# Six norms between the stages of a transformer kernel: a scratch power, an earlier split of weights, and one square on another engine

## The chip, the cores and the metric

The kernel runs as one program on one core of a Trainium2 chip. The core has five engines with queues of their own: TensorE (PE, matmuls), VectorE (DVE), ScalarE (ACT), GpSimd (POOL) and SyncE (SP, which here issues nearly all loads). They run side by side and wait for one another by semaphores. The metric is the time of one execution on the device in microseconds (us), lower is better.

## The reference

256 tokens of width 1024 in fp32 pass through one block with mixers and a mixture of experts, a final norm, and then a second block of two layers. The change lies around the norms of the second block and the norm that ends the first. The second block computes:

```
def rmsnorm(x, g):
    xf = x.astype(f32)
    y = xf * lax.rsqrt(jnp.mean(xf * xf, axis=-1, keepdims=True) + NORM_EPS)
    return (y * g.astype(f32)).astype(x.dtype)

def swiglu(x, w_in, w_out):
    gate, up = jnp.split(x @ w_in, 2, axis=-1)
    return (jax.nn.silu(gate) * up) @ w_out

for i in range(2):      # layer 0: y = dilated window attention, layer 1: y = latent attention
    x = x + 0.5 * swiglu(rmsnorm(x, norm_gains[i, 0]), ffn_w_in[i, 0], ffn_w_out[i, 0])
    x = x + attention_i(rmsnorm(x, norm_gains[i, 1]))
    x = x + 0.5 * swiglu(rmsnorm(x, norm_gains[i, 2]), ffn_w_in[i, 1], ffn_w_out[i, 1])
```

The first block ends with `rms_norm(x, norm_final)` of the tokens after its experts.

## The kernel before

The tokens lie in `X` as two tiles (t = 0, 1) of 128 rows by 1024 columns. Six phases follow the experts: FFN, dilated attention, FFN, FFN, latent attention, FFN. Each phase n = 0 to 5 is opened by `norm_and_transpose`. There ACT squares each tile of `X` with a sum over its columns (L97), POOL makes a scalar step (L109) and the power -0.5 (L111) of the sums, DVE scales the tile by it (L125), TensorE transposes the scaled tile (L137), ACT copies the transposes into `XH` (L100) and DVE computes the rest `XL` (L129). `XH` is the high part in the reduced fp32r type, `XL` what is left of the fp32 value; a product of fp32 precision is made of three fp32r matmuls, high by high, high by low and low by high.

An FFN runs over 11 x 2 chunks of weights (j = 0, 1 are two buffers). SP loads a chunk's gate and up columns into `RAW` (L169, two transfers of 512 KB) and its down rows (L172, one). ACT makes the high part `HI` of gate/up (L178) and of down (L198), DVE the low part `LO` (L189, and L183 in two halves for the very first chunk; L222 for down). TensorE does the gate/up product (L255, 48 matmuls), ACT the SiLU (L203), DVE the multiplication (L228), and TensorE the down product (L265), which accumulates in PSUM over all chunks. At the end DVE adds the result to `X` (L244). SP waits for all buffers of `RAW` to come free from the phase before, and only then loads chunk j=0 and, behind it, j=1.

The order on each engine is that of the code; every engine's queue is in order. At a transition ACT runs `first_high` (the high part of the first chunk of the next phase, j=0) ahead of the squares, and DVE runs `first_low` (the first half of its low part ahead of the scaling, the second half behind). The chunk j=1 of an FFN is split behind the norm, L178 on ACT and L189 on DVE. The dilated and latent phases have a `first_high` and `first_low` of their own (L679 and L749 on DVE).

Phase 0 is different: the norm is taken behind the experts in `experts`, where the final norm of the first block and the first norm of the second are folded together. ACT squares the two tiles of `X` and of `XNF`, which is `X` times the final norm's gain (L1980, four squares; `XNF` is made by DVE, L2085). POOL then makes two scalar steps (L1989, L1990), an addition (L1993) and one power over four columns (L1995), and DVE scales `XN` (L119) and `X` (L121). Before these, as in the other phases, ACT and DVE split the first FFN chunk.

Of the kernel before, what the change touches and what calls it, by code (L numbers as in the profile page):

```python
# [16 lines left out]
ALU = mybir.AluOpType  # L17
# [6 lines left out]
D = 1024  # L24
KT = D // 128
# [57 lines left out]

def norm_and_transpose(nc, M, n, g0, first_high, first_low):

# [17 lines left out]
    def pool():  # L103
        if n == 0:
            return
        for t in range(NT):
            r = RS[:, t:t + 1]
# [36 lines left out]
def ffn(nc, M, n_norm, f, w_in, w_out, raw_free):  # L144
# [47 lines left out]
    def act():  # L192
# [13 lines left out]

        high_parts(0, 0, first=True)
        high_parts(1, 0)
        silu(0, 0)
# [7 lines left out]
    def dve():  # L217
# [13 lines left out]

        low_parts(0, 0, first=True)
        low_parts(1, 0)
        hidden(0, 0)
# [49 lines left out]

    return sync, act, dve, pe, lambda: gu_high(0, 0), first_low

# [1355 lines left out]
def experts(nc, M, A):  # L1642
# [318 lines left out]
    def act():  # L1961
# [14 lines left out]
        for n, (x, sums) in enumerate(((M.X, M.SS), (M.XNF, M.SSB))):  # L1976
            for t in range(NT):
                a.wait_ge(s.fin, 1 + n * (1 + t))
                a.wait_ge(M.mix.sq, 4 + NT + 2 * n + t)
                a.activation(M.JUNK, x[:, t], ACT.Square, scale=D ** -0.5,  # L1980
                             accum_out=sums[:, t:t + 1]).then_inc(M.mix.sq, 1)

    def pool():
# [7 lines left out]
        p.wait_ge(M.mix.rs, 6)  # L1991
        p.wait_ge(M.mix.sq, 4 + 3 * NT)
        p.tensor_tensor(M.RSB[:, NT:2 * NT], M.RSB[:, NT:2 * NT], M.SSB[:, 0:NT], ALU.add).then_inc(M.mix.rs, 1)  # L1993
# [3 lines left out]
    def dve():  # L1997
# [86 lines left out]
        for t in range(NT):  # L2084
            v.tensor_tensor(M.XNF[:, t], M.X[:, t], M.NFR, ALU.mult).then_inc(s.fin, 1)  # L2085
        for part in range(2):
            M.first_low(part)
# [35 lines left out]
def program(nc, A, out):  # L2123

    with ExitStack() as c:
# [195 lines left out]
        before = [after_experts]  # L2321
        for n, kind in enumerate(("ffn", "dilated", "ffn", "ffn", "latent", "ffn")):
            if kind == "ffn":
                sync, act, dve, pe, high, low = ffn(nc, M, n, n_ffn, A["ffn_w_in"][n_ffn // 2, n_ffn % 2], A["ffn_w_out"][n_ffn // 2, n_ffn % 2],
# [141 lines left out]
```

## Time and profile before

| what | value |
| --- | --- |
| three runs | 1951.84, 1954.29 and 4834.58 us, median 1954.29 us |
| profiled execution | 1952.21 us, of which the core's span is 1950.4 us |
| TensorE busy | 1845.8 us (95%), mean granted clock 0.979 |
| DVE, ACT, POOL busy | 891.2 us (46%), 727.2 us (37%), 107.2 us (5%) |
| chain that ended last | PE 76%, DMA 14%, DVE 4%, ACT 3%, POOL 1% |
| bytes read from memory | 439.95 MB, 226 GB/s over the span |

The profile shows one execution, taken by the hardware profiler. Times in its rows are us from the start of the span, unless they are marked ns. A row of a timeline holds the start, the length, the engine, the line of the kernel, the operation, what it writes and reads, and in brackets how long the engine was idle before it and what released it. The chain that ended last is followed back from the last instruction: at each step to what released it, or to the instruction before it on its engine. The granted clock is TensorE's, as a share of full speed (1.00 is 2.4 GHz, 0.50 is 1.2 GHz). "SPq" is SyncE's queue of load issues, "PEld" TensorE's loading of weights.

### The profile page before, as it was taken

The numbers are of one execution on the slowest core, as the hardware profiler recorded it, in microseconds if no ns is written. First come the engines' busy times: TensorE is split into PE (matmuls) and PEld (weight loads), VectorE is DVE, ScalarE is ACT, GpSimd is POOL, SyncE is SP. The second block draws the span as 40 slices with busy tenths as digits, with TensorE's granted clock in tenths as the row PEclk, the third lists the DMA queues.
The fourth block names the chain that finished last, engine by engine and source line by source line (L and its number), as shares of the span: only waits on it lengthen the run. The fifth ranks groups of instructions, "written<-read, shape, count | busy, mean of one in ns | idle before, by whom it ended". The sixth has DMA issues, their size and how long they took to land.

```text
span 1950.4 us, 29881 instructions
## 1 busy us (share of the span) xinstructions
PE 1845.8 (95%) x11572; PEld 1423.1 (73%) x11572; DVE 891.2 (46%) x1313; ACT 727.2 (37%) x1165; POOL 107.2 (5%) x110
## 2 busy tenths in 40 slices
PE   5999699999999969999999999999999998899998
PEld 2876444444344449998899997799989997759998
DVE  4243312222222254545777774545555454635454
ACT  3353122122121133444555553444444443634443
POOL 1010000000000000000221211000000001200000
PEclk8999799999999989999999999999999999999999
DMA  9865299999999966665755442466566665026663
GB/s 371 300 240 200 86 408 422 422 422 422 422 422 422 422 213 184 189 187 152 221 151 137 129 129 65 130 187 179 150 194 182 178 184 206 1 65 194 186 180 108
DMA packets 316421, 441.85 MB, mean 227 GB/s; under 512 B 10821, under 2 KB 269509, under 8 KB 288453
## 3 DMA queue, kind: packets, MB, share of 16 engines
q1 hardware_dynamic: 313528, 431.59, 63.9%
q0 software_dynamic: 2560, 8.40, 1.2%
q10 hardware_dynamic: 272, 1.05, 0.1%
q8 instruction: 38, 0.62, 0.1%
q14 instruction: 23, 0.19, 0.0%
HBM read 439.95 MB, written 1.05 MB: 226 GB/s over the span
## 4 chain that ended last, share of the span: by engine, by line
PE 76%; DMA 14%; DVE 4%; ACT 3%; POOL 1%; issue 1%; SPq 0%; DVEq 0%; POOLq 0%; ACTq 0%
PE PS L255 25%; DMA R<-w_up 13%; PE PS L265 12%; PE PS L349 10%; PE PS L1853 6%; PE PS L1520 4%; PE PS L1914 2%; PE PS L636 1%; PE PS L1042 1%; PE PS L1629 1%; PE PS L1833 1%; PE PS L421 1%; DMA R<-w_ada 1%; PE PS L1177 1%; PE PS L495 1%
## 5 line engine op out<-in xcount | busy, mean ns | idle before, releaser
L255 PE MATMUL PS<-XH,HI 128*128 128x256 f32 x1408 | 400.3, 284 | 3.3 <-DVE XL L129 1.8
L255 PE MATMUL PS<-XL,HI 128*128 128x256 f32 x1408 | 398.5, 283 | 0.0
L255 PE MATMUL PS<-XH,LO 128*128 128x256 f32 x1408 | 398.5, 283 | 0.0
L255 PEld LDWEIGHTS PS<-XH,HI 128*128 128x128 f32 x1408 | 269.7, 192 | 9.0 <-DVE LO L189 2.3
L255 PEld LDWEIGHTS PS<-XL,HI 128*128 128x128 f32 x1408 | 269.8, 192 | 3.8
L255 PEld LDWEIGHTS PS<-XH,LO 128*128 128x128 f32 x1408 | 269.8, 192 | 0.0
L189 DVE TENSOR_TENSOR LO<-RAW,HI 128x2048 fp32r<-128x2048 f32 x84 | 192.6, 2293 | 117.2 <-ACT HI L178 117.2
L198 ACT ACTIVATE HI<-RAW 128x1024 fp32r<-128x1024 f32 x88 | 93.7, 1065 | 293.0 <-PE PS L265 293.0
L222 DVE TENSOR_TENSOR LO<-RAW,HI 128x1024 fp32r<-128x1024 f32 x88 | 107.8, 1225 | 194.5 <-ACT HI L198 194.5
L1853 PE MATMUL PS<-SPLIT,ARENA 128*64 128x512 f32 x512 | 170.0, 594 | 13.1 <-DMA R<-w_up 13.1
L178 ACT ACTIVATE HI<-RAW 128x2048 fp32r<-128x2048 f32 x88 | 167.9, 1908 | 3.0 <-DMA RAW<-ffn_w_in 1.5
L265 PE MATMUL PS<-HI,HL 128*128 128x512 f32 x352 | 139.1, 395 | 0.0
L265 PE MATMUL PS<-LO,HH 128*128 128x512 f32 x352 | 139.1, 395 | 0.0
L265 PE MATMUL PS<-HI,HH 128*128 128x512 f32 x352 | 139.0, 395 | 0.0
L349 PE MATMUL PS<-HI,XL 128*128 128x384 f32 x384 | 135.8, 354 | 2.4 <-DVE LO L336 2.2
L349 PE MATMUL PS<-HI,XH 128*128 128x384 f32 x384 | 130.4, 340 | 0.0
L349 PE MATMUL PS<-LO,XH 128*128 128x384 f32 x384 | 130.3, 339 | 0.0
L1853 PEld LDWEIGHTS PS<-SPLIT,ARENA 128*64 128x64 f32 x512 | 53.7, 137 | 87.1 <-issue 59.0
L1853 PE MATMUL PS<-RAW,ARENA 128*64 128x512 f32 x384 | 112.5, 593 | 1.6 <-ACT ARENA L1709 1.6
L1766 DVE TENSOR_TENSOR ARENA<-ARENA,PS 128x512 f32<-128x512 f32 x16 | 17.4, 1085 | 197.9 <-ACT ARENA L1714 197.9
L1914 PE MATMUL PS<-R,ARENA 128*64 128x512 f32 x480 | 106.3, 595 | 0.1
L1853 PEld LDWEIGHTS PS<-RAW,ARENA 128*64 128x64 f32 x384 | 35.8, 137 | 74.3 <-issue 72.5
(335 smaller groups left out, 2940.3 us busy)
## 6 DMA issues: line engine op xcount, KB each, us to landing
RAW<-ffn_w_in SPq DMA_DIRECT2D x176, 512.0 KB, 5.1
R<-w_down SPq DMA_DIRECT2D x64, 1024.0 KB, 17.7
RAW<-w_gate SPq DMA_DIRECT2D x48, 1024.0 KB, 20.3
SPLIT<-w_up SPq DMA_DIRECT2D x48, 1024.0 KB, 23.5
RAW<-ffn_w_out SPq DMA_DIRECT2D x88, 512.0 KB, 3.6
RAW<-a_w_in SPq DMA_DIRECT2D x69, 512.0 KB, 5.3
R<-w_ada SPq DMA_DIRECT2D x24, 1024.0 KB, 7.5
SPLIT<-w_gate SPq DMA_DIRECT2D x16, 1024.0 KB, 23.4
```

What stands on the lines that cost most here:

```text
L178: a.activation(M.HI[:, j, 0:2048], M.RAW[:, j, 0:2048], ACT.Copy).then_inc(s.gu_hi[j], 1)
L189: v.tensor_tensor(M.LO[:, j, 0:2048], M.RAW[:, j, 0:2048], M.HI[:, j, 0:2048].bitcast(f32), ALU.subtract).then_inc(s.gu_lo[j], 1)
L198: a.activation(dn(M.HI, j), dn(M.RAW, j), ACT.Copy).then_inc(s.dn_hi[j], 1)
L222: v.tensor_tensor(dn(M.LO, j), dn(M.RAW, j), dn(M.HI, j).bitcast(f32), ALU.subtract).then_inc(s.dn_lo[j], 1)
L255: m = e.matmul(GU[j][:, T * q:T * q + T], gu(w, j)[:, q, k, :], x[:, k, :], start=(k == 0 and n == 0), stop=(k == KT - 1 and n == 2))
L265: m = e.matmul(Y[:, 2 * t + q], h[:, j, 128 * t:128 * t + 128], dn(w, j)[:, 512 * q:512 * q + 512], start=first and n == 0, stop=last and ...
L349: m = e.matmul(FB[t][:, 0:AW], x[:, k, 128 * t:128 * t + 128], part(w, slot)[:, k].rearrange("p g n -> p (g n)"), start=(k == 0 and n == 0 ...
L421: return e.matmul(SCORES[h][t][:, g * w:(g + 1) * w], QT[64 * h:64 * h + 64, j, g, 128 * t:128 * t + 128], KTT[64 * h:64 * h + 64, j, g, 0 ...
L495: m = e.matmul(M.OB[64 * h:64 * h + 64, 128 * t:128 * t + 128], V[:, j, kt, 128 * g + 64 * h:128 * g + 64 * h + 64], PT[f % 2][h][:, 128 * ...
L1520: mm = e.matmul(FB[n % 2][:, 256 * m:256 * m + 256], l, r, start=(k == 0 and q == 0), stop=(k == KT - 1 and q == 2))
L1853: mm = e.matmul((GB, UB)[m // 4][CAP * x:CAP * x + CAP], M.XG[:, k, CAP * x:CAP * x + CAP], w[x][:, 512 * kk:512 * kk + 512], start=k == 0 ...
L1914: mm = e.matmul(PS[CAP * x:CAP * x + CAP, 2 + q, :], M.HT[:, 128 * f + CAP * x:128 * f + CAP * x + CAP], w[x][:, at:at + 512], start=f == ...
```

## The change

There are three edits.

First, POOL makes a power of one scratch column (`RSH`, set to 1.0 at the start) ahead of the norms n = 1, 3 and 4, when the SiLU of the last chunk of the FFN before is done (`ready`).

Second, `first_high` of an FFN now covers both chunks: ACT makes the high part of j=0 and of j=1 ahead of the squares, and DVE makes the low part of j=1 as the first thing behind `XL`, ahead of the low parts of the down rows. This holds for n = 0, 2, 3 and 5.

Third, in the norm of phase 0 the fourth square, tile 1 of `XNF`, moves from ACT to DVE, as a multiply with a sum (`tensor_tensor_reduce`) ahead of the two halves of the first low part. POOL waits for three squares of ACT and for the one of DVE.

```diff
@@ norm_and_transpose
     def pool():
         if n == 0:
             return
+        if ready:
+            p.wait_ge(*ready)
+            p.tensor_tensor(M.RSH[:, 0:1], M.RSH[:, 0:1], M.HF[:, 0:1], ALU.pow).then_inc(M.passed, 1)
         for t in range(NT):
@@ ffn, act
-        high_parts(0, 0, first=True)
-        high_parts(1, 0)
+        for j in range(2):
+            high_parts(j, 0, first=True)
         silu(0, 0)
@@ ffn, dve
-        low_parts(0, 0, first=True)
-        low_parts(1, 0)
+        gu_low(1, 0)
+        for j in range(2):
+            low_parts(j, 0, first=True)
         hidden(0, 0)
@@ ffn, its return
-    return sync, act, dve, pe, lambda: gu_high(0, 0), first_low
+    def first_high():
+        for j in range(2):
+            gu_high(j, 0)
+
+    return sync, act, dve, pe, first_high, first_low
@@ experts, act
-            for t in range(NT):
+            for t in range(NT - n):
                 a.wait_ge(s.fin, 1 + n * (1 + t))
@@ experts, pool
-        p.wait_ge(M.mix.sq, 4 + 3 * NT)
+        p.wait_ge(M.mix.sq, 4 + 3 * NT - 1)
+        p.wait_ge(s.fin, 4)
@@ experts, dve
             v.tensor_tensor(M.XNF[:, t], M.X[:, t], M.NFR, ALU.mult).then_inc(s.fin, 1)
+        v.wait_ge(s.fin, 3)
+        v.tensor_tensor_reduce(out=M.YS, in0=M.XNF[:, 1], in1=M.XNF[:, 1], scale=1 / D, scalar=0.0, op0=ALU.mult, op1=ALU.add,
+                               accum_out=M.SSB[:, 1:2]).then_inc(s.fin, 1)
         for part in range(2):
@@ program
+            ready = (M.ffn.silu[1], FF_TWICE * n_ffn) if n in (1, 3, 4) else None
+            p.memset(M.RSH[:], 1.0).then_inc(M.ones_set, 1)
```

On ACT at n=3, from the last chunk of the second FFN to the first SiLU of the third, the rows were these (`f_gu_in1` is the load of gate/up of j=1, `f_dn_in1` that of down):

```order
L205 ACTIVATE HH<-ARENA 128x256 [waits f_h_done1]
L178 ACTIVATE HI<-RAW 128x2048 [waits f_gu_used0,f_gu_in0]
L97 ACTIVATE ARENA,SS<-X 128x1024 [waits squared,x_ready] x2
L100 ACTIVATE XH<-PS,GC 128x256 [waits turned] x8
L198 ACTIVATE HI<-RAW 128x1024 [waits f_dn_used0,f_dn_in0]
L178 ACTIVATE HI<-RAW 128x2048 [waits f_gu_used1,f_gu_in1]
L198 ACTIVATE HI<-RAW 128x1024 [waits f_dn_used1,f_dn_in1]
```

With the change (L208, L181 and L201 are the former L205, L178 and L198) they are:

```order
L208 ACTIVATE HH<-ARENA 128x256 [waits f_h_done1]
L181 ACTIVATE HI<-RAW 128x2048 [waits f_gu_used0,f_gu_in0]
L181 ACTIVATE HI<-RAW 128x2048 [waits f_gu_used1,f_gu_in1]
L97 ACTIVATE ARENA,SS<-X 128x1024 [waits squared,x_ready] x2
L100 ACTIVATE XH<-PS,GC 128x256 [waits turned] x8
L201 ACTIVATE HI<-RAW 128x1024 [waits f_dn_used0,f_dn_in0]
L201 ACTIVATE HI<-RAW 128x1024 [waits f_dn_used1,f_dn_in1]
```

The copy that waits for the load of j=1 moved from behind the `XH` copies to ahead of both squares.

On DVE at n=0, behind the experts, the rows were these:

```order
L2085 TENSOR_TENSOR ARENA<-X,ARENA 128x1024 x2
L183 TENSOR_TENSOR LO<-RAW,HI 128x1024 x2
L119 TENSOR_SCALAR ARENA<-ARENA,RSB 128x1024 x2
L121 TENSOR_SCALAR X<-ARENA,RSB 128x1024 x2
L129 SCALAR_TENSOR_TENSOR XL<-PS,GC,XH 128x256 x8
L222 TENSOR_TENSOR LO<-RAW,HI 128x1024
L189 TENSOR_TENSOR LO<-RAW,HI 128x2048
L222 TENSOR_TENSOR LO<-RAW,HI 128x1024
```

With the change (L2094, L186, L192 and L225 are the former L2085, L183, L189 and L222) they are:

```order
L2094 TENSOR_TENSOR ARENA<-X,ARENA 128x1024 x2
L2096 ISA ARENA,SSB<-ARENA 128x1024
L2096 ISA SSB 128x1
L186 TENSOR_TENSOR LO<-RAW,HI 128x1024 x2
L122 TENSOR_SCALAR ARENA<-ARENA,RSB 128x1024 x2
L124 TENSOR_SCALAR X<-ARENA,RSB 128x1024 x2
L132 SCALAR_TENSOR_TENSOR XL<-PS,GC,XH 128x256 x8
L192 TENSOR_TENSOR LO<-RAW,HI 128x2048
L225 TENSOR_TENSOR LO<-RAW,HI 128x1024 x2
```

The square with its sum (two rows, L2096) came in ahead of the two low halves, and the gate/up low part of j=1 moved ahead of the first down low part.

On POOL from the norm of phase 0 to that of phase 1, with the change, the rows are:

```order
L1997 TENSOR_SCALAR RSB<-SS 128x2
L1998 TENSOR_SCALAR RSB<-SS 128x2
L2002 TENSOR_TENSOR RSB<-RSB,SSB 128x2
L2004 TENSOR_TENSOR RSB<-RSB,HF 128x4
L108 TENSOR_TENSOR RSH<-RSH,HF 128x1
L112 TENSOR_SCALAR RS<-SS 128x1
L114 TENSOR_TENSOR RS<-RS,HF 128x1
```

The scratch power L108 is new; the rows around it are the former L1989, L1990, L1993, L1995, L109 and L111, in their order.

## Rows read from the trace of the kernel before

**Rows 1.** Page, part 4: shares of the last-ending chain by engine.
```profile
PE 76%; DMA 14%; DVE 4%; ACT 3%; POOL 1%; issue 1%; SPq 0%; DVEq 0%; POOLq 0%; ACTq 0%
```

**Rows 2.** POOL's timeline (start us, us, engine, line, operation): powers, n=0 to 4.
```profile
715.17 1.00 POOL L1995 TENSOR_TENSOR RSB<-RSB,HF 128x4 f32<-128x4 f32 x1
...
911.03 2.33 POOL L111 TENSOR_TENSOR RS<-RS,HF 128x1 f32<-128x1 f32 x1
...
1230.74 0.55 POOL L111 TENSOR_TENSOR RS<-RS,HF 128x1 f32<-128x1 f32 x1
...
1426.78 1.39 POOL L111 TENSOR_TENSOR RS<-RS,HF 128x1 f32<-128x1 f32 x1
...
1622.63 2.42 POOL L111 TENSOR_TENSOR RS<-RS,HF 128x1 f32<-128x1 f32 x1
```

**Rows 3.** Timelines of n=0: ACT, DVE, POOL; brackets: idle time before.
```profile
709.87 1.06 ACT L1980 ACTIVATE ARENA<-X 128x1024 f32<-128x1024 f32 x1 [1.88 <-DVEq L2082]
...
709.94 2.36 DVE L2085 TENSOR_TENSOR ARENA<-X,ARENA 128x1024 f32<-128x1024 f32 x2 [0.76 <-DVE X L1799]
...
712.22 2.35 DVE L183 TENSOR_TENSOR LO<-RAW,HI 128x1024 fp32r<-128x1024 f32 x2
...
712.35 1.14 POOL L1989 TENSOR_SCALAR RSB<-SS 128x2 f32<-128x2 f32 x1 [502.68 <-ACT ARENA L1980]
...
713.56 1.06 POOL L1990 TENSOR_SCALAR RSB<-SS 128x2 f32<-128x2 f32 x1
```

**Rows 4.** Timelines of n=3: DVE's subtraction, second scaling; TensorE's first product.
```profile
1426.55 1.22 DVE L183 TENSOR_TENSOR LO<-RAW,HI 128x1024 fp32r<-128x1024 f32 x1
...
1429.66 0.75 DVE L125 TENSOR_SCALAR ARENA<-X,RS 128x1024 f32<-128x1024 f32 x1 [0.71 <-POOL RS L111]
...
1432.56 0.55 PE L255 MATMUL PS<-XH,HI 128*128 128x256 f32 x1 [0.26 <-DVE XL L129]
```

**Rows 5.** DVE's timeline: subtractions beside the powers, n=1, 2, 4.
```profile
910.80 2.15 DVE L679 TENSOR_TENSOR LO<-RAW,HI 128x1920 fp32r<-128x1920 f32 x1
...
1230.83 1.22 DVE L183 TENSOR_TENSOR LO<-RAW,HI 128x1024 fp32r<-128x1024 f32 x1
...
1622.40 2.25 DVE L749 TENSOR_TENSOR LO<-RAW,HI 128x2016 fp32r<-128x2016 f32 x1
```

**Rows 6.** TensorE's waits: line, waited for: us in total, times, longest.
```profile
PE PS L255 <- DVE LO L189: 1.5, 3, 0.5
...
PEld PS L255 <- DVE LO L189: 2.3, 4, 0.7
```

**Rows 7.** Stretches: busy PE, PEld, DVE, ACT, POOL; granted clock, DMA, GB/s.
```profile
1432.50:1434.00 1.50, 1.44 (x7) 1.48 (x8) 1.50 (x5) 1.50 (x6) 0.00 (x0) 0.50 0.59 155
...
717.00:721.00 4.00, 3.73 (x17) 3.35 (x17) 2.63 (x5) 1.55 (x5) 0.00 (x0) 0.54 0.74 203
...
721.00:727.00 6.00, 6.00 (x48) 5.89 (x48) 5.43 (x9) 5.16 (x8) 0.00 (x0) 1.00 0.19 53
```

**Rows 8.** Page, part 5: ACT's copies L178 in all FFNs.
```profile
L178 ACT ACTIVATE HI<-RAW 128x2048 fp32r<-128x2048 f32 x88 | 167.9, 1908 | 3.0 <-DMA RAW<-ffn_w_in 1.5
```

**Rows 9.** Timelines of n=5: load queue's issue of j=1; ACT's first square.
```profile
1714.29 1.81 SPq L169 DMA_DIRECT2D RAW<-ffn_w_in  x2
...
1749.06 1.06 ACT L97 ACTIVATE ARENA<-X 128x1024 f32<-128x1024 f32 x1 [3.88 <-DVE X L1010]
```

**Rows 10.** Load queue's line L169, 1420 to 1422: issues, time to landing.
```profile
L169 SPq DMA_DIRECT2D RAW<-ffn_w_in x2: 372/767/1162, 1419.8 to 1420.4; - x2
...
DMA to landing us min/median/max: 7.2/7.7/8.3
```

**Rows 11.** ACT's timeline at n=3: copy of j=0, first square.
```profile
1423.17 1.91 ACT L178 ACTIVATE HI<-RAW 128x2048 fp32r<-128x2048 f32 x1 [1.54 <-DMA RAW<-ffn_w_in]
...
1425.27 1.06 ACT L97 ACTIVATE ARENA<-X 128x1024 f32<-128x1024 f32 x1 [0.18 <-DVE X L244]
```

**Rows 12.** DVE's groups by shape: an operation with a reduction, 768 columns.
```profile
L448 DVE CUSTOM_DVE_ANT_0 ARENA<-PS,MASK 128x768 f32<-128x768 f32 x8 | 7.7, 958 | 12.7 <-PE PS L421 12.7
```

More of the change, by code:

```diff
@@ L81, in wait, with norm_and_transpose @@
         self.eng.wait_ge(self.sem, self.base + self.n)
-def norm_and_transpose(nc, M, n, g0, first_high, first_low):
+def norm_and_transpose(nc, M, n, g0, first_high, first_low, ready):
     X, XN, SS, RS, GC, XH, XL = M.X, M.XN, M.SS, M.RS, M.GC, M.XH, M.XL
@@ L2336, in program @@
                 M.first_high, M.first_low = high, low
-            n_act, n_pool, n_dve, n_pe = norm_and_transpose(nc, M, n, KT * n, high, low)
+            n_act, n_pool, n_dve, n_pe = norm_and_transpose(nc, M, n, KT * n, high, low, ready)
             phases.append((sync, n_act, act, n_pool, pool, n_dve, dve, n_pe, pe))
@@ L2368, in _ @@
             p.memset(M.MR, 0.0).then_inc(M.ones_set, 1)
-            p.wait_ge(M.ones_set, 3)
+            p.memset(M.RSH[:], 1.0).then_inc(M.ones_set, 1)
+            p.wait_ge(M.ones_set, 4)
             mixer[2]()
```

## The prediction

> **What bounds the kernel now.** I read the page's chain that ended last first: TensorE holds 76% of the chain, DMA 14%, POOL 1% [rows 1]. The DMA share is the middle of the expert loop, which the change does not touch. A microsecond therefore counts only where TensorE stands still, and around the change that is the six transitions, in which a norm stands between the last product of one stage and the first of the next. I number them by the norm: n=0 (experts to the first feed-forward part, FFN), n=1 (FFN to dilated attention), n=2 (back), n=3 (FFN to FFN), n=4 (FFN to latent attention), n=5 (back). Then I read each transition's timeline, engine by engine, and last the load queue.
>
> **Edit 1, a scratch power on POOL ahead of the norm (n=1, 3, 4).** The reader is to see that the powers of one column differ widely: 2.33, 1.39 and 2.42 us at n=1, 3, 4, but 0.55 at n=2 [rows 2]. The three long ones follow some 190 us without a power, so it looks as if the first power were cold. Two readings of the same rows speak against it. The power at n=0 comes after POOL stood idle for 502.68 us [rows 3] and takes 1.00 us for four columns [rows 2]: nothing of a cold start shows. And each long power ends just after a DVE subtraction of two SBUF tensors ends. n=1: the subtraction 910.80 + 2.15 = 912.95, the power 911.03 + 2.33 = 913.36. n=3: 1426.55 + 1.22 = 1427.77 [rows 4], the power 1428.17. n=4: 1624.65 and 1625.05 [rows 2, 5]. That is 0.40 to 0.41 us each time, whatever the length. At n=2 the power started 0.09 us before the subtraction and was not held [rows 2, 5]. So the three powers wait for DVE, and what ran before on POOL does not matter. The scratch power waits for the FFN's last SiLU, some 5 us earlier; behind it on POOL stand only the norm's own steps, which wait longer anyway. It costs its 0.55 us while POOL is idle and gives 0. If coldness were real after all, the norm's two scalings (L125) would be bounded by DVE itself: about 1.2 us each at n=1 and n=4 (second scaling right behind the first and the subtraction), an estimate from [rows 2, 4, 5]. Edit 1: 0, with -2.4 as its other end.
>
> The Trainium skill ("SBUF — State Buffer", section "Who interferes with whom") says that a VectorE instruction with two SBUF inputs contends with a GpSimd instruction that reads SBUF, and that whoever starts first holds the port pair. The trace agrees for the held powers (0.40 to 0.41 us behind DVE). It differs in the other direction: by that rule the subtraction at n=2 would have been held too, and it took its usual 1.22 us [rows 5]. By the page the scratch power gains 0 as well.
>
> **Edit 2, the second first-chunk's high part (HI, j=1) ahead of the squares (n=0, 2, 3, 5), with its low part first on DVE behind XL.** What it removes: TensorE ends the first gate/up product and waits for LO of j=1 (L189). There are three such waits, 0.5 us each as the matmuls count it and up to 0.7 as the weight loads do [rows 6]. They are at n=0, 2 and 5. I take 0.65 us each, bounds 0.5 and 0.7: the subtraction, which takes as long as two of 1024 columns (2.35 us [rows 3]), now starts when XL (L129) is done, before the first product of some 6 us [rows 7] ends, and the displaced subtraction L222 is wanted only by the down product behind the second one. So -0.65 at each of n=0, 2, 5.
>
> What it costs: one 1.91 us copy (L178 [rows 8]) ahead of the squares, and a wait for the load of j=1. At n=5, the tighter of n=2 and n=5, they are issued at 1714.3 and ACT idles 3.88 us before the square at 1749.06 [rows 9]: cost 0. At n=0 ACT waited 1.88 us for DVE before the first square [rows 3], and the copy takes 1.91: cost 0 to 0.1.
>
> At n=3 there is no such cover, and this is the largest term. All waits for RAW's buffers stand ahead of the first load, so the two loads of j=1 are issued only at 1419.8 and 1420.4. They land 7.2 us (the lesser of the two) and 8.3 us later: the second at 1428.7 [rows 10]. Before, ACT copied j=0 at 1423.17 and squared at 1425.27 [rows 11]. ACT runs in order, so both squares now stand behind the copy of j=1: 1428.7 + 1.9 = 1430.6, 5.3 us late. Some of that comes back, because DVE's subtraction (until 1427.77) is then over and the power is not held: from a square's start to the power's start it is 1.51 us (1425.27 to 1426.78 [rows 2, 11]) and the power is 0.55, so the first scaling comes at 1432.7. The second square ends 2.48 us after the first began, as at n=0 (709.87 to 712.35 [rows 3]), at 1433.1. Its POOL scalar is held by the first scaling (0.75 us) until 1433.5, and the power follows: the second scaling comes at 1434.15 instead of 1429.66 [rows 4]. That is 4.5 us late. The first product began 2.90 us behind it, at 1432.56, and now begins at 1437.05 [rows 4].
>
> The clock takes a little back. Before, that product began at a granted 0.50 (1.2 GHz; 1432.5 to 1434.0), so its first 1.4 us did half the work. At n=0, after a longer stand, the clock was 0.54 while the transposes ran (717 to 721) and 1.00 from 721, as the product began [rows 7]. If n=3 does as n=0, the product runs at 2.4 GHz and gains up to 0.7 us; if not, the low stretch lengthens by about as much. n=3: bounds +3.8 and +5.2; I take +4.0, near n=0's case, since its stand is the nearest in length. No wait for LO is there to be saved at n=3 ([rows 6] counts three).
>
> **Edit 3, the fourth square of n=0 on DVE.** ACT is freed of 1.24 us. DVE gets a multiply with a sum over 1024 columns of two SBUF inputs: an instruction of that kind took 0.96 us for 768 columns [rows 12], so up to 1.28, and DVE's plain products of 1024 took 2.36 / 2 = 1.18 [rows 3]; I take 1.25. Before, POOL had four steps here. The two scalars (L1989, L1990) took 1.14 and 1.06 us, each ending about 0.05 us behind a DVE subtraction (712.22 + 2.35 for the two) [rows 3], and the power was free after DVE fell silent at 714.57. Now three such DVE operations run back to back from 712.30 until 712.30 + 1.25 + 2.35 = 715.9. If POOL's first scalar slips in ahead of the new square, the power is the one held by the last subtraction and ends near 716.75 (a held power of one column ended 0.40 behind DVE and a free one took 0.55, so four columns end 0.85 behind). If it is held too, each step is held by the next DVE operation, and the power starts free near 716.05 and ends near 717.05. Before, it ended at 715.17 + 1.00 = 716.17 [rows 2]. So +0.6 to +0.9 where 1.24 us less on ACT was to help; +0.75 taken. Were POOL not held, DVE itself would be ready at 715.9: -0.3. With edit 2's -0.65, n=0 gives +0.1, bounds -0.95 and +0.35.
>
> **Sum.** n=0 +0.1, n=1 0, n=2 -0.65, n=3 +4.0, n=4 0, n=5 -0.65: +2.8 us. The profiled run took 1952.21 us (span 1950.4 and 1.8 around it), so 1955.0. The median of the three runs, 1954.29, is 2.1 above the profiled run and the lowest run 0.4 below it, so runs alone move by some 2 us.
>
> **Rivals.**
> 1. *The powers were cold.* For it: the 190 us of silence before each long one. Against it: n=0's 1.00 us after 500 us, and the constant 0.40 us. n=1 and n=4 would give 1.2 each: 1955.0 - 2.4 = 1952.6. The Trainium skill ("GPSIMD Engine Reference", section 2.1) says that the first call to a freshly loaded kernel pays about 6 us; no power here shows such a time. Chance 0.10.
> 2. *The load of j=1 is in time at n=3*, since the queue may finish transfers in another order: then n=3 gives 0 and the sum is +0.1 - 1.3 = -1.2, 1951.0. Against it: the landing of 8.3 us in the same queue order, which the change does not touch. Chance 0.08.
> 3. *n=3 loses the whole 5.3 us and the clock stays low through half of its first product*: 48 products take 6.0 us at full clock [rows 7], so 3 us of them would take 3 more: 1952.2 - 1.2 + 5.3 + 3.0 = 1959.3. For it: the longer stand of TensorE. Chance 0.15.
> 4. *The other side: the FFN loops fall into a later rhythm.* On DVE the low part of down chunk j=0 now stands behind 2.3 us of gate/up work, and the in-order load queue waits for it before it issues the gate/up load of j=1. If that load came late in each later half-step, all 88 would wait. It decides at 39 / 88 = 0.44 us per half-step: 1952.2 + 39 = 1991. Against it: in 88 copies ACT waited 3.0 us in all, 1.5 of it for loads [rows 8], so loads are ahead. The chance is 0.01.
>
> **How the numbers follow.** My forecast, with its own range 1952.5 to 1957.5, has 0.65. Together with rivals 1 to 3 it fills 0.98, and 0.01 is left for larger gains. 1955.0 is the likeliest case. The range 1950.5 to 1959.5 takes in rivals 1, 2 and most of 3, and the 2 us by which runs differ. All these lie within 0.5% of before, and a measurement of this kernel tells about 2% from no change: faster 0.01, same 0.98, slower 0.01.
>
> **What would show each step.** Right: at n=1 and n=4 the real power still takes about 2.3 us and ends 0.4 us behind DVE's subtraction, with a 0.5 us scratch power some 5 us ahead; at n=3 ACT's second copy waits for a DMA and the first square starts near 1430 instead of 1425; the waits for LO at L189 are gone from TensorE at n=0, 2, 5; at n=0 the four-column power ends later than before in spite of the shorter row on ACT. Wrong: short powers at n=1 and n=4 (rival 1), a square at n=3 that starts about when it did (rival 2), or load waits inside the FFN loops (rival 4).

## The result, and the profile after

The changed kernel took 1955.88 us (median of 22 runs, 1954.02 to 1957.83), the kernel before 1953.01 us (median of 22, without one run of 4834.58 us 1948.47 to 1954.88). The ratio is 1.0017, with a 95% interval from 1.0011 to 1.0024: 0.17% slower, by 2.9 us of the medians or 3.3 us of the ratio. By a bound of 2% this is the same. The prediction was 1955.0 us, a sum of +2.8 us.

The profiled execution of the changed kernel took 1957.25 us, with a span of 1955.2 us (before: 1950.4) and a mean granted clock of 0.974 (before: 0.979). Its line numbers moved by 3 to 9: L181 is the former L178, L186 L183, L192 L189, L114 L111, L128 L125, L259 L255, and L1997, L1998, L2002 and L2004 are L1989, L1990, L1993 and L1995.

POOL's timeline after the change (start us, us, engine, line, operation; brackets: idle before and its releaser): the norm of n=0, then the scratch power L108 and the first real power L114 at n=1, 3 and 4.

```profile
716.32 1.26 POOL L1997 TENSOR_SCALAR RSB<-SS 128x2 f32<-128x2 f32 x1 [505.59 <-ACT ARENA L1988]
717.66 1.07 POOL L1998 TENSOR_SCALAR RSB<-SS 128x2 f32<-128x2 f32 x1
718.81 1.05 POOL L2002 TENSOR_TENSOR RSB<-RSB,SSB 128x2 f32<-128x2 f32 x1
719.94 1.01 POOL L2004 TENSOR_TENSOR RSB<-RSB,HF 128x4 f32<-128x4 f32 x1
...
909.15 0.56 POOL L108 TENSOR_TENSOR RSH<-RSH,HF 128x1 f32<-128x1 f32 x1 [188.21 <-ACT ARENA L206]
...
915.13 2.33 POOL L114 TENSOR_TENSOR RS<-RS,HF 128x1 f32<-128x1 f32 x1
...
1421.63 0.54 POOL L108 TENSOR_TENSOR RSH<-RSH,HF 128x1 f32<-128x1 f32 x1 [186.42 <-ACT ARENA L206]
...
1432.54 0.54 POOL L114 TENSOR_TENSOR RS<-RS,HF 128x1 f32<-128x1 f32 x1
...
1627.81 2.42 POOL L114 TENSOR_TENSOR RS<-RS,HF 128x1 f32<-128x1 f32 x1
```

The scratch powers take 0.54 to 0.56 us some 5 us ahead of the norm, and the real powers at n=1 and n=4 still take 2.33 and 2.42 us, as in [rows 2]. At n=0 the first three POOL steps now all take over 1 us (1.26, 1.07 and 1.05). Before, two such steps were long [rows 3], and the addition ahead of the power was short, as POOL's timeline of the kernel before shows:

```profile
714.89 0.20 POOL L1993 TENSOR_TENSOR RSB<-RSB,SSB 128x2 f32<-128x2 f32 x1 [0.28 <-ACT ARENA L1980]
```

DVE's timeline beside two of these places: n=0 (the new square and the two low halves) and n=1 (the subtraction).

```profile
716.30 1.23 DVE L2096 CUSTOM_DVE_ANT_0 ARENA<-ARENA 128x1024 f32<-128x1024 f32 x1
...
717.46 2.35 DVE L186 TENSOR_TENSOR LO<-RAW,HI 128x1024 fp32r<-128x1024 f32 x2
720.98 1.42 DVE L122 TENSOR_SCALAR ARENA<-ARENA,RSB 128x1024 f32<-128x1024 f32 x2 [1.17 <-POOL RSB L2004]
...
914.90 2.15 DVE L687 TENSOR_TENSOR LO<-RAW,HI 128x1920 fp32r<-128x1920 f32 x1
```

The square ends at 717.53 and POOL's first step at 717.58; the two low halves end at about 718.69 and 719.81, and the next two steps at 718.73 and 719.86. Each POOL step ends 0.04 to 0.05 us behind a DVE operation. At n=1 the subtraction ends at 917.05 and the power at 917.46, 0.41 us behind.

Timelines of n=3 after the change: ACT (copies of j=0 and j=1, first square), DVE (both scalings) and TensorE (transposes, first product).

```profile
1423.89 1.92 ACT L181 ACTIVATE HI<-RAW 128x2048 fp32r<-128x2048 f32 x1 [1.43 <-DMA RAW<-ffn_w_in]
1429.23 1.91 ACT L181 ACTIVATE HI<-RAW 128x2048 fp32r<-128x2048 f32 x1 [3.42 <-DMA RAW<-ffn_w_in]
1431.05 1.04 ACT L97 ACTIVATE ARENA<-X 128x1024 f32<-128x1024 f32 x1
...
1433.11 0.75 DVE L128 TENSOR_SCALAR ARENA<-X,RS 128x1024 f32<-128x1024 f32 x1 [4.52 <-POOL RS L114]
1434.57 0.75 DVE L128 TENSOR_SCALAR ARENA<-X,RS 128x1024 f32<-128x1024 f32 x1 [0.70 <-POOL RS L114]
...
1433.92 3.68 PE L140 MATMUL PS<-ID,ARENA 128*128 128x128 f32 x16 [7.19 <-DVE ARENA L128]
1437.86 0.55 PE L259 MATMUL PS<-XH,HI 128*128 128x256 f32 x1 [0.26 <-DVE XL L132]
```

ACT waits 3.42 us for the load of j=1, and the first square comes at 1431.05, where before it was 1425.27 [rows 11]. The first product of the FFN starts at 1437.86 (before 1432.56 [rows 4]). Of these 5.30 us the run itself was 0.83 late when n=3 began (the first addition to `X` at 1424.67, before at 1423.84), so the change costs 4.47 here.

The page of the changed kernel, part 5, has ACT's copies:

```profile
L181 ACT ACTIVATE HI<-RAW 128x2048 fp32r<-128x2048 f32 x88 | 167.4, 1905 | 5.8 <-DMA RAW<-ffn_w_in 4.8
```

Its list of TensorE's waits (us in total, times, longest) has this row left for the first products; the wait for `LO` of gate/up that stood in [rows 6] has none any more:

```profile
PE PS L259 <- DVE XL L132: 1.0, 4, 0.3
```

ACT's waits for loads grew from 1.5 [rows 8] to 4.8 us, and these are the two waits at n=3: 1.43 us for j=0, as before [rows 11], and 3.42 us for j=1. The other copies of the 88 do not wait for loads.

**The stages in all profiles.** To see each transition with the stage behind it, I cut every trace at the same points: POOL's first scalar at n=0, and at n=1 to 5 DVE's first addition to `X` at the end of the stage before. A column holds us from one point to the next, and in brackets TensorE's mean granted clock there. The kernels below the second line are those of the experiments; the one with both low halves behind the scalings has an order of its own on DVE at n=1 to 5.

| kernel | n=0 | n=1 | n=2 | n=3 | n=4 | n=5 |
| --- | --- | --- | --- | --- | --- | --- |
| before | 195.74 (0.98) | 319.55 (0.98) | 196.20 (0.99) | 195.85 (0.99) | 127.78 (0.95) | 195.70 (1.00) |
| changed | 195.87 (0.97) | 317.28 (0.99) | 195.20 (0.99) | 200.20 (0.97) | 126.34 (0.96) | 196.75 (0.98) |
| edit 1 alone | 195.76 (0.97) | 317.33 (0.99) | 195.96 (0.99) | 196.24 (0.98) | 127.90 (0.95) | 195.70 (1.00) |
| edit 2 alone | 194.98 (0.98) | 317.01 (0.99) | 195.42 (0.99) | 199.99 (0.97) | 127.88 (0.95) | 194.95 (1.00) |
| edit 3 alone | 196.53 (0.98) | 317.69 (0.99) | 196.92 (0.98) | 196.02 (0.99) | 127.94 (0.95) | 195.70 (1.00) |
| both low halves behind the scalings | 195.74 (0.98) | 319.05 (0.99) | 196.76 (0.98) | 195.01 (1.00) | 128.62 (0.95) | 195.43 (1.00) |
| changed, n=3 in old order | 195.81 (0.97) | 317.21 (0.99) | 195.21 (0.99) | 196.25 (0.99) | 123.47 (0.99) | 196.73 (0.98) |
| the same again | 196.41 (0.97) | 317.89 (0.99) | 195.19 (0.99) | 196.25 (0.99) | 123.48 (0.99) | 196.78 (0.98) |
| edit 2, not at n=3 | 194.98 (0.98) | 316.71 (0.99) | 195.43 (0.99) | 195.73 (1.00) | 123.61 (0.99) | 195.19 (0.99) |
| edit 2, early loads | 194.98 (0.98) | 319.72 (0.98) | 195.43 (0.99) | 196.18 (0.98) | 126.34 (0.96) | 196.78 (0.98) |
| changed, early loads | 196.45 (0.97) | 317.89 (0.99) | 195.18 (0.99) | 195.49 (0.99) | 126.39 (0.95) | 194.95 (1.00) |
| early loads alone | 195.73 (0.98) | 317.83 (0.99) | 196.93 (0.98) | 195.74 (1.00) | 123.62 (0.99) | 195.95 (0.99) |

From before to the changed kernel the columns give +0.13, -2.27, -1.00, +4.35, -1.44 and +1.05; the part ahead of n=0 was 3.97 us longer in this execution (POOL's first scalar at 716.32, before at 712.35 [rows 3]). The change adds to that part one setting of the scratch column and ACT's copy of j=1, and neither shows in it: the same scalar came at 713.03 to 713.52 in five other kernels with edit 2 (716.57 in a sixth), and at 713.05 to 714.20 in the four others without it. Together that is the 4.8 us between the two spans. Only n=3 stands out against what the other kernels show in its column: 195.0 to 196.3 us wherever the copy of j=1 does not wait for its load, 200.0 and 200.2 where it does.

### The profile page after: what moved, and what is told of

Read it like the earlier page. It is cut to its first block, busy times and chain, and to the rows that moved or that the text cites. A ratio compares the mean times of both kernels' runs of the same rounds, so it can differ in the third digit from the quotient of the medians.

```text
span 1955.2 us, 29884 instructions
## 1 busy us (share of the span) xinstructions
PE 1847.1 (94%) x11572; PEld 1429.1 (73%) x11572; DVE 892.1 (46%) x1315; ACT 725.7 (37%) x1163; POOL 108.7 (6%) x114
## 3 DMA queue, kind: packets, MB, share of 16 engines
q10 hardware_dynamic: 272, 1.05, 0.1%
HBM read 439.95 MB, written 1.05 MB: 226 GB/s over the span
## 4 chain that ended last, share of the span: by engine, by line
PE 77%; DMA 14%; DVE 4%; ACT 2%; POOL 1%; issue 1%; SPq 1%; POOLq 0%; DVEq 0%; ACTq 0%
PE PS L259 26%; PE PS L269 12%; DMA R<-w_up 12%; PE PS L357 10%; PE PS L1861 6%; PE PS L1528 4%; PE PS L1922 2%; PE PS L1841 1%; PE PS L644 1%; PE PS L1050 1%; PE PS L1637 1%; PE PS L429 1%; DMA R<-w_down 1%; DMA R<-w_ada 1%; PE PS L503 1%
## 5 line engine op out<-in xcount | busy, mean ns | idle before, releaser
L259 PE MATMUL PS<-XH,HI 128*128 128x256 f32 x1408 | 400.9, 285 | 1.0 <-DVE XL L132 1.0
L259 PE MATMUL PS<-XL,HI 128*128 128x256 f32 x1408 | 399.6, 284 | 0.0
L259 PE MATMUL PS<-XH,LO 128*128 128x256 f32 x1408 | 399.4, 284 | 0.0
L259 PEld LDWEIGHTS PS<-XH,HI 128*128 128x128 f32 x1408 | 270.8, 192 | 6.2 <-issue 2.5
L259 PEld LDWEIGHTS PS<-XL,HI 128*128 128x128 f32 x1408 | 271.0, 192 | 3.8
L259 PEld LDWEIGHTS PS<-XH,LO 128*128 128x128 f32 x1408 | 271.0, 192 | 0.0
L192 DVE TENSOR_TENSOR LO<-RAW,HI 128x2048 fp32r<-128x2048 f32 x84 | 192.6, 2292 | 113.9 <-ACT HI L181 113.9
L201 ACT ACTIVATE HI<-RAW 128x1024 fp32r<-128x1024 f32 x88 | 93.2, 1066 | 294.5 <-PE PS L269 294.5
L225 DVE TENSOR_TENSOR LO<-RAW,HI 128x1024 fp32r<-128x1024 f32 x88 | 107.4, 1225 | 195.9 <-ACT HI L201 195.9
L181 ACT ACTIVATE HI<-RAW 128x2048 fp32r<-128x2048 f32 x88 | 167.4, 1905 | 5.8 <-DMA RAW<-ffn_w_in 4.8
## 6 DMA issues: line engine op xcount, KB each, us to landing
RAW<-w_gate SPq DMA_DIRECT2D x48, 1024.0 KB, 20.3
```

The costliest lines, as they stand in the source:

```text
L181: a.activation(M.HI[:, j, 0:2048], M.RAW[:, j, 0:2048], ACT.Copy).then_inc(s.gu_hi[j], 1)
L192: v.tensor_tensor(M.LO[:, j, 0:2048], M.RAW[:, j, 0:2048], M.HI[:, j, 0:2048].bitcast(f32), ALU.subtract).then_inc(s.gu_lo[j], 1)
L201: a.activation(dn(M.HI, j), dn(M.RAW, j), ACT.Copy).then_inc(s.dn_hi[j], 1)
L225: v.tensor_tensor(dn(M.LO, j), dn(M.RAW, j), dn(M.HI, j).bitcast(f32), ALU.subtract).then_inc(s.dn_lo[j], 1)
L259: m = e.matmul(GU[j][:, T * q:T * q + T], gu(w, j)[:, q, k, :], x[:, k, :], start=(k == 0 and n == 0), stop=(k == KT - 1 and n == 2))
```

## The experiments

Each kernel was timed in five rounds beside the kernel before; the ratios have 95% intervals. Line numbers of the rows are those of the kernel named.

### Edit 1: cold, or held by DVE

The first kernel adds only the scratch power to the kernel before.

```diff
+        if ready:
+            p.wait_ge(*ready)
+            p.tensor_tensor(M.RSH[:, 0:1], M.RSH[:, 0:1], M.HF[:, 0:1], ALU.pow).then_inc(M.passed, 1)
         for t in range(NT):
...
```

> The kernel before with the scratch powers alone. Theory A (the real powers are held by DVE's subtraction, not cold): the real powers of n=1 and n=4 keep 2.3 and 2.4 us and end 0.4 us behind the subtraction, that of n=3 keeps 1.4 us, and the time is that of the kernel before within 0.5 us. Rival B (the powers are cold): they take 0.55 us each and the time falls by 2 to 3 us.

The second is the kernel before without any scratch power. There DVE makes both halves of the low part behind the scalings, so that no subtraction runs beside the powers.

```diff
-        if n:
-            first_low(0)
         if n == 0:
...
                 v.tensor_scalar(XN[:, t], X[:, t], RS[:, t:t + 1], None, ALU.mult).then_inc(M.xn_done, 1)
+            first_low(0)
             first_low(1)
```

> The kernel before, with no scratch power, but DVE makes both halves of the first low part behind both scalings, so that no subtraction of two SBUF tensors runs beside the powers at n=1 to n=5. Theory A (held by DVE): the powers of n=1, 3 and 4 take 0.55 us each although POOL stood idle for some 190 us before, and the first scaling comes 0.4 to 2 us earlier; XL starts about when it did, since the halves now stand between the scalings and XL, so the time is within 1 us of the kernel before. Rival B (cold): the powers still take 1.4 to 2.4 us, and XL comes 1 to 2 us later at each of n=1 and n=4, so the time rises by 2 to 4 us.

POOL's timeline of the kernel with the scratch power alone, n=1:

```profile
906.92 0.56 POOL L108 TENSOR_TENSOR RSH<-RSH,HF 128x1 f32<-128x1 f32 x1 [188.89 <-ACT ARENA L206]
...
912.90 2.33 POOL L114 TENSOR_TENSOR RS<-RS,HF 128x1 f32<-128x1 f32 x1
```

POOL's timeline of the kernel with both halves behind the scalings, n=1, 3 and 4:

```profile
911.78 0.19 POOL L109 TENSOR_SCALAR RS<-SS 128x1 f32<-128x1 f32 x1 [194.57 <-ACT ARENA L97]
912.06 0.55 POOL L111 TENSOR_TENSOR RS<-RS,HF 128x1 f32<-128x1 f32 x1
...
1427.87 0.54 POOL L111 TENSOR_TENSOR RS<-RS,HF 128x1 f32<-128x1 f32 x1
...
1622.87 0.54 POOL L111 TENSOR_TENSOR RS<-RS,HF 128x1 f32<-128x1 f32 x1
```

A power 6 us before does not shorten the real one, and after 194.57 us without any work on POOL and one scalar step of 0.19 us, the power takes 0.55 us if DVE does not subtract beside it. The power is not cold; DVE's subtraction holds it. The times were 1951.66 us (ratio 0.9995, 0.9987 to 1.0004) and 1952.95 us (1.0004, 0.9994 to 1.0014): neither differs from before. In the second kernel the powers end 0.8 to 1.9 us earlier, counted from the first addition to `X`, and the time gains nothing by it, since the subtraction now stands ahead of `XL`: TensorE waits for `XL` 2.7 us at n=1 and 2.3 at n=4, by its list of waits, where before it was 0.3 and 0.7.

### Edit 3 alone

```diff
-            for t in range(NT):
+            for t in range(NT - n):
                 a.wait_ge(s.fin, 1 + n * (1 + t))
...
+        v.wait_ge(s.fin, 3)
+        v.tensor_tensor_reduce(out=M.YS, in0=M.XNF[:, 1], in1=M.XNF[:, 1], scale=1 / D, scalar=0.0, op0=ALU.mult, op1=ALU.add,
+                               accum_out=M.SSB[:, 1:2]).then_inc(s.fin, 1)
```

> The kernel before with the third edit alone (the fourth square of n=0 on DVE). Theory A: moving the square gains nothing, because POOL's steps are held by DVE's operations of two SBUF inputs and DVE has one more of them: the first three POOL steps end about 0.05 us behind the square and the two subtractions, the power starts free, and it ends 0.75 us (0.6 to 0.9) later against DVE's first product of this norm than in the kernel before. Median +0.7 us against before. Rival B: the ACT row, shorter by one square of 1.24 us, sets the end, and the power comes up to 1.2 us earlier: median -1.2 us.

1953.31 us, ratio 1.0003 (0.9994 to 1.0013): +0.9 us by the medians, too little to be told from nothing by the times alone. The trace tells it. POOL's timeline of this kernel at n=0, and DVE's first scaling:

```profile
713.45 1.26 POOL L1989 TENSOR_SCALAR RSB<-SS 128x2 f32<-128x2 f32 x1 [503.09 <-ACT ARENA L1980]
714.78 1.07 POOL L1990 TENSOR_SCALAR RSB<-SS 128x2 f32<-128x2 f32 x1
715.93 1.05 POOL L1994 TENSOR_TENSOR RSB<-RSB,SSB 128x2 f32<-128x2 f32 x1
717.07 1.00 POOL L1996 TENSOR_TENSOR RSB<-RSB,HF 128x4 f32<-128x4 f32 x1
...
718.11 1.42 DVE L119 TENSOR_SCALAR ARENA<-ARENA,RSB 128x1024 f32<-128x1024 f32 x2 [1.17 <-POOL RSB L1996]
```

From POOL's first scalar to DVE's scaling it is 4.66 us; before it was 716.21 - 712.35 = 3.86. The same +0.80 stands in every kernel with edit 3 (changed: 720.98 - 716.32 = 4.66) and in none without it, and the column n=0 of the table has it (196.53 against 195.74). The shorter row on ACT gains nothing.

### Edit 2 alone, and what n=3 does in it

Edit 2 alone is the second part of the diff of the change, without the first and third.

```diff
-        high_parts(0, 0, first=True)
-        high_parts(1, 0)
+        for j in range(2):
+            high_parts(j, 0, first=True)
...
```

> The kernel before with the second edit alone (high part of j=1 ahead of the squares, its low part first behind XL). Theory A: no wait for the low part of gate/up is left on TensorE at n=0, 2 and 5 (-0.65 us each, -1.95 together), and at n=3 the copy waits for the load until about 5 us after the first copy, so that the first product begins 4.4 us late (+4.0 to +4.4 for the transition). Median +2.2 us against before. Rival B: the loss at n=3 needs the other two edits, or lies in the clock after the norm: median about 0, with the first product of n=3 where it was (some 6.1 us behind the last addition to X of the FFN before, as against 10.5 by theory A).

1955.07 us, ratio 1.0018 (1.0009 to 1.0027): edit 2 alone is as slow as all three (1.0017). ACT's timeline at n=3 has the same wait for the load as the changed kernel, and the first product begins 10.4 us behind the last addition to `X` (1434.14 against 1423.72; before 5.9 us, 1432.56 against 1426.63):

```profile
1425.51 1.91 ACT L178 ACTIVATE HI<-RAW 128x2048 fp32r<-128x2048 f32 x1 [3.60 <-DMA RAW<-ffn_w_in]
```

The next kernel is the changed one with the old order at n=3 alone; the other transitions keep edit 2.

```diff
-        for j in range(2):
-            high_parts(j, 0, first=True)
+        high_parts(0, 0, first=True)
+        high_parts(1, 0, first=n_norm != 3)
...
     def first_high():
-        for j in range(2):
+        for j in range(1 if n_norm == 3 else 2):
             gu_high(j, 0)
```

> The changed kernel, but at n=3 (FFN to FFN) the chunk j=1 is split in the old order: its high part behind the XH copies, its low part behind the first down low part. Theory A (the load of j=1 holds ACT's squares at n=3): the loss of n=3, some 4.3 us, is gone, so about 1951.5 us, 1 to 1.5 us below the kernel before, and the first square of n=3 follows the copy of j=0 within 0.5 us. Rival B (the loss comes from the moved square at n=0 or from the scratch powers): the time stays within 1 us of the changed kernel, about 1955.5 us.

1948.52 us, ratio 0.9988 (0.9979 to 0.9996). The loss of n=3 is gone, as its timelines of ACT, POOL and DVE show: the square follows the one copy, and the power is held by the subtraction again, although a scratch power ran 6 us before.

```profile
1426.23 1.06 ACT L97 ACTIVATE ARENA<-X 128x1024 f32<-128x1024 f32 x1
...
1421.77 0.54 POOL L108 TENSOR_TENSOR RSH<-RSH,HF 128x1 f32<-128x1 f32 x1 [186.43 <-ACT ARENA L206]
...
1427.74 1.39 POOL L114 TENSOR_TENSOR RS<-RS,HF 128x1 f32<-128x1 f32 x1
...
1427.51 1.22 DVE L186 TENSOR_TENSOR LO<-RAW,HI 128x1024 fp32r<-128x1024 f32 x1
```

But by its median this kernel is 3 us lower than I expected. By the ratio it is 2.3 us below before (0.8 to 4.1), where the expectation had 1 to 1.5. I come back to it below.

### The load in time

Here the first loads of an FFN that follows another FFN no longer wait until all buffers of `RAW` are free; the loop's own wait for each buffer is enough. First with all three edits, then with edit 2 alone, then with none.

```diff
         for j in range(2):
-            for wait in raw_free:
+            for wait in raw_free[:1] if len(raw_free) == 1 else []:
                 wait(sp, j)
```

> The changed kernel, but at n=3 the load queue does not wait for all of RAW's buffers ahead of the first load: each load waits for its own buffer alone, as in the FFN loops. Theory A (the late landing of j=1 holds the squares): the loads are issued up to 9 us earlier, that of j=1 lands before 1424, ACT's two copies run back to back, the first square of n=3 starts about when it did in the kernel before (up to 0.5 us later), and the time falls by about 4.2 us to some 1951.7. Rival B (the copy of j=1 waits for its HI buffer or something else, not for the load): nothing changes at n=3 and the time stays near 1955.9 us.

> The kernel before with the second edit, and the first loads of each FFN that follows an FFN issued as soon as their own buffer is free, not behind the release of all buffers. The first and the third edit are left out. Theory A: at n=3 the load of j=1 lands before ACT has finished the copy of j=0, both copies run back to back, and the loss of 4.4 us is gone, while n=0, 2 and 5 keep their 0.65 us each; the power at n=3 is held by DVE's subtraction again (1.39 us). Median -2 to -3 us against before, 0.7 below the changed kernel with the early loads. Rival B: the early loads and the earlier copies are taken back elsewhere (loads in the FFN loop, the clock behind the norm), median within 0.7 us of before.

> The kernel before with the early first loads alone, none of the three edits. It is the control for the kernel with edit two and early loads. Theory A: the first copy of n=3 waited 1.54 us for its load, but the norm behind it waits for the FFN's last addition to X, 0.18 us after the copy: the earlier load gains 0 to 0.2 us there, and the three waits for the low part stay: median -0.2 us against before. Rival B: the gain of the combined kernel comes from the early loads themselves: median -2 us.

The times were 1952.79 us (1.0005, 0.9997 to 1.0014), 1950.56 us (0.9988, 0.9979 to 0.9997) and 1951.99 us (1.0001, 0.9992 to 1.0010). The first is a miss in part: by the ratios it is 2.3 us below the changed kernel, and the expectation had 4.2. The stage of n=3 gave back the whole loss (200.20 to 195.49 us in the table), so what is missing lies elsewhere. ACT's timeline at n=3 of the kernel with edit 2 and early loads, and the load queue's issues of gate/up there:

```profile
1420.90 3.70 ACT L178 ACTIVATE HI<-RAW 128x2048 fp32r<-128x2048 f32 x2
1424.62 1.06 ACT L97 ACTIVATE ARENA<-X 128x1024 f32<-128x1024 f32 x1
...
1404.42 1.00 SPq L169 DMA_DIRECT2D RAW<-ffn_w_in  x2
...
1412.87 1.01 SPq L169 DMA_DIRECT2D RAW<-ffn_w_in  x2
```

Issued 10.3 us before the first addition to `X` (1423.20 here) instead of 4.3 us before it (with edit 2 alone, 1416.67 and 1420.93), the load of j=1 is there when ACT wants it; both copies run back to back and the column n=3 falls from 200.0 to 196.2 (with all three edits from 200.2 to 195.5). So it is the load's landing, not the additional copy, that cost at n=3. The early loads alone give 0.5 us by the medians and nothing by the ratio, within what runs wander, so the 1.9 us of the combined kernel (2.3 by the ratio; 2 to 3 were expected) are edit 2's.

### Edit 2 where it pays, and the kernel that came out too low

Edit 2 at n=0, 2 and 5 only, without the first and the third edit (the same lines as above, put into the kernel before), and the kernel with n=3 in the old order once more.

> The kernel before with the second edit at n=0, 2 and 5 alone: n=3 keeps its order, and the first and the third edit are left out. Theory A: three waits for the low part go (0.5 to 0.65 us each) and nothing is lost: median -1.5 to -1.9 us against before, about the same as the kernel with the second edit and the early loads (-1.9 measured), and 0.8 us below the changed kernel with n=3 in the old order, which carries the third edit. Rival B: the first or the third edit helps when edit two no longer costs at n=3: then this kernel is slower than the changed kernel with n=3 in the old order, by 1 us or more.

> The changed kernel with n=3 in the old order once more, for its median: the first time it was 3.6 us below before, where the sum of its parts (+0.8 for n=0's power, -0.5 to -0.65 for each of n=0, 2 and 5) says -0.7 to -1.15. Theory A: the rest was the wandering of single runs: median -0.5 to -1.5 us against before. Rival B: it repeats: -3 us or more, and something in this kernel gains 2 us that the rows read so far do not show.

1949.00 us (0.9985, 0.9976 to 0.9994) and 1948.96 us (0.9984, 0.9975 to 0.9993). TensorE's list of waits in the first of them (us in total, times, longest) has one wait of the matmuls for `LO` of j=1 left, at n=3, where the order is the old one:

```profile
PE PS L257 <- DVE LO L189: 0.5, 1, 0.5
```

For the second it is rival B: by the medians the 3 us repeat (by the ratio 3.1, with an interval from 1.4 to 4.9, just outside the 0.7 to 1.15 that the sum says). The stage table says where they lie in the profiles. In this kernel, both times, the stage of n=4 takes 123.5 us at a granted clock of 0.99, in the kernel before 127.8 us at 0.95. The next two answers are of equal stretches of 34 us behind the norm of n=4, each beginning 26 us behind its first addition to `X`, then of pieces of 4 us (us, busy PE, PEld, DVE, ACT, POOL, granted clock, DMA share, GB/s). The kernel before:

```profile
1645.69:1679.69 34.00, 27.79 (x135) 24.46 (x137) 16.65 (x59) 15.82 (x47) 6.45 (x8) 0.85 0.00 1
...
1643.69:1647.69 4.00, 1.72 (x14) 1.48 (x13) 1.41 (x5) 0.94 (x4) 0.89 (x2) 1.00 0.31 125
1647.69:1651.69 4.00, 3.72 (x15) 3.42 (x16) 1.18 (x6) 1.93 (x5) 0.00 (x0) 0.68 0.00 0
...
1671.69:1675.69 4.00, 4.00 (x14) 3.73 (x13) 2.03 (x9) 1.97 (x8) 0.00 (x0) 0.50 0.00 0
```

The changed kernel with n=3 in the old order:

```profile
1647.05:1681.05 34.00, 27.32 (x166) 23.69 (x167) 19.32 (x71) 18.09 (x52) 8.35 (x10) 1.00 0.01 1
...
1645.05:1649.05 4.00, 1.69 (x15) 1.46 (x14) 1.41 (x5) 0.95 (x4) 0.90 (x2) 1.00 0.28 116
1649.05:1653.05 4.00, 3.73 (x22) 3.30 (x22) 1.23 (x7) 2.43 (x6) 0.00 (x0) 1.00 0.00 0
...
1673.05:1677.05 4.00, 4.00 (x33) 3.33 (x32) 2.56 (x11) 3.36 (x13) 0.00 (x0) 1.00 0.00 0
```

In both kernels TensorE stands for over half of the first 4 us (busy 1.72 and 1.69). Before, the granted clock then falls to 0.68 and later to 0.50 (1.2 GHz), and 135 matmuls are recorded in the 34 us; in the other kernel it stays at 1.00 and 166 are. TensorE's 622 matmuls of this stage are the same in both. The table has three forms of this stage: 127.8 to 127.9 us (before, and each edit alone), 126.3 to 126.4 us, and 123.5 to 123.6 us; the kernel with both low halves behind the scalings, whose order differs there, has 128.6. One profile of each kernel cannot say whether the edits decide the form. The kernel with early loads alone speaks against it: it has the short form in its profile, which was its fastest run (1947.89 us, its median is 1951.99). The changed kernel with early loads, whose rows at n=3 are as good as those of n=3 in the old order (195.49 and 196.25 us), is 4 us slower in the median; its profile has the form of 126.4 us, and the granted clock of its 12 runs had a median of 0.9755, against 0.9785 and 0.978 in the two series of the other. That fits the clock as the cause and does not show it. What decides the form I could not settle: one execution of each kernel is profiled, and the stages of the others cannot be seen.

For the first of the two kernels theory A holds in sign and place (three savings, nothing lost at n=3), and it is level with the other as the fastest measured. Its 2.95 us are more than the 1.5 to 1.9 expected, but these lie within its interval (1.2 to 4.7), and its profile has the short form of n=4 too.

## Why the prediction was right, point by point

**Edit 1, 0 us: right.** The long powers stayed (2.33, 2.42 us, 0.40 to 0.41 us behind DVE's subtraction), the scratch power alone had no effect clear of noise (0.9995) and the power after 194 us of idling was short once the subtraction was away. Rival 1 (cold powers, -2.4 us) is refuted at its step, the 190 us of silence.

**Edit 2 at n=0, 2 and 5, -0.65 us each: right where the clock is high, a little small.** The wait for `LO` of gate/up is gone from TensorE's list. At n=0 the column reads 194.98 in all three kernels with edit 2 and without edit 3, and 195.73 to 195.76 in the four with neither edit: -0.75. At n=5, among kernels at a granted clock of 1.00, it is 194.95 against 195.70: again -0.75. At n=2, at a clock of 0.99, 195.2 to 195.4 stands against 196.0 to 196.2: -0.5 to -1.0. The working took 0.65 between 0.5 and 0.7.

The working put these waits down to the places n=0, 2 and 5 and found none to save at n=3. In the traces they go with the clock instead. I take all transitions in the old order, leaving out the kernel with both low halves behind the scalings. In the 13 where the granted clock of the first product's first 1.5 us was 0.98 to 1.00, TensorE waited 0.5 us for `LO`; in the six where it was 0.50 to 0.55, its matmuls did not wait at all. A product that starts at the low clock ends later, and the subtraction is done by then. Before, n=3 is one of the six (0.50 [rows 7]); in the four kernels whose product at n=3 ran at 1.00 in the old order, the wait stands there too. So the gain is smaller where the clock is low, as in the changed kernel at n=0: with edits 2 and 3 together the product's first 1.5 us ran at 0.50 to 0.86 in all four kernels, with edit 3 alone at 1.00, and the column falls from 196.53 only to 195.81 to 196.45. That n=0 came out at +0.13 where +0.1 was forecast is therefore in part luck: two of these four kernels have +0.7.

**Edit 2 at n=3, +4.0 us: right in its place and mechanism, and short by 0.35.** The stage grew by 4.35 us in the changed kernel and by 4.14 with edit 2 alone. Seen from the beginning of the transition (0.83 us later in this run), the copy of j=1 began at 1428.40 where the working had 1428.7, the second scaling came at 1433.74 (1434.15), and the first product at 1437.03 (1437.05): the prediction fits to 0.02 us, by two errors that cancel. The load landed 0.3 us earlier than in [rows 10], and the way from the second scaling to the first product took 1437.86 - 1434.57 = 3.29 us instead of the 2.90 of before. What failed is the step on the clock. I took n=0 as a model, where the clock was back at 1.00 when the product began, and expected up to 0.7 us from it. The stretches of the changed kernel at n=3:

```profile
1433.90:1437.60 3.70, 3.68 (x16) 3.28 (x16) 2.26 (x3) 1.24 (x4) 0.55 (x2) 0.50 0.00 0
1437.80:1439.60 1.80, 1.74 (x8) 1.77 (x9) 1.80 (x6) 1.80 (x6) 0.00 (x0) 0.50 0.86 238
1439.60:1444.00 4.40, 4.40 (x38) 4.40 (x38) 4.40 (x6) 1.68 (x2) 0.00 (x0) 0.99 0.52 140
```

The transposes ran wholly at 0.50, and the product still did for its first 1.7 us, 0.3 us longer than before (until 1434.0 [rows 4, 7]). The clock gave nothing back, and the way with the slower transposes took 0.4 more. At n=0 itself the changed kernel's product did not begin at 1.00 either (0.81 over its first 1.5 us). Rivals 2 and 3 are out: the load was not in time, and the low stretch did not last through half of the product.

**Edit 3, +0.75 us: right.** It measured +0.80, in the case "if it is held too": three POOL steps held in turn by the square and the two subtractions, the power free. The new square took 1.23 us (1.25 taken). By the Trainium skill ("SBUF — State Buffer", "Who interferes with whom") a VectorE instruction with two SBUF inputs contends with a GpSimd instruction that reads SBUF; the trace agrees here too, three times within 0.05 us.

**The sum and the rest.** The parts measured alone add up: -0.4 (edit 1), +2.6 (edit 2) and +0.9 us (edit 3) make +3.1, all together +2.9, forecast +2.8. Each of these medians is known to some 1.8 us only, so that they agree within 0.3 us is in part luck. What the forecast left out is the clock in the stages behind n=1, n=4 and n=5, where the pair of profiles moved by -2.3, -1.4 and +1.1 us without an edit of the change on the way (for n=5, against -0.75 by it). For this change it was small in the medians. For the kernel with n=3 in the old order it was not: the sum said -0.7 to -1.15, and it measured -3.0 and -3.6 us by the medians, -3.1 and -2.3 by the ratios. That the clock made this difference fits the traces and is not shown. Rival 4 did not come: ACT's other copies wait no more for loads than they did.

## What to carry to other kernels

Before an operation is moved ahead in an in-order queue, look at when its input lands, at each place where the code runs: three of four places gained 0.5 to 1.0 us each here where TensorE ran at full clock, and the fourth lost more than 4, because only there the copy had to wait for its load, which was issued some 5 us before the copy could have begun and took 8 us to land. A wait that is to be removed may itself hang on the clock: look at the granted clock of the work that stands before it. A long first instruction behind a silent engine isn't yet a cold one: compare its end with what the neighbour on the same memory does, and look for a place where the silence is longer and the instruction short. Moving work from one engine to another can lengthen the path that it was to shorten, if the second engine's operations hold up a third engine on that path, as DVE's additional operation did with POOL's steps at n=0; of this change only the second edit, at n=0, 2 and 5, is worth keeping (1949.0 us, 0.15% under before).

## What the runs showed of the hardware that I had not expected

The granted clock of one and the same stage has distinct forms, with 123.5, 126.4 and 127.9 us for n=4 (mean clock 0.99, 0.95 to 0.96, 0.95), and 317 against 319.6 us for n=1 (0.99, 0.98), at about the same share of standing TensorE (busy 20.3 of the first 25 us of n=1 before, 20.7 in the changed kernel). They may make much of what single runs of a kernel differ by; one execution of each kernel is profiled, so this is not shown. In 46 of the 89 runs of the kernel before that were made beside the experiments the mean span was 1952.0 us where the mean granted clock was 0.975 (12 runs), 1949.9 us at 0.977 (30 runs) and 1946.2 us at 0.980 (4 runs). Two kernels with rows as good at the place that was changed differed by 4 us in their medians (1952.79 and 1948.52), and a difference of 1 us needs the rows of the place itself: these repeated to 0.01 us (4.66 against 3.86 at n=0) while the spans wandered by several.
